# The mixer's output projection: plain float32 products, or two float32r terms of each operand

## The chip, the cores and the metric

One core of one Trainium2 chip runs the whole program in one launch. The metric is the device time of one execution in microseconds; the numbers given are medians of several runs. A profiled execution has its own time, and its span reaches from the first to the last instruction.

## The reference, cut to what matters

Two transformer-like blocks over 1024 tokens of width 1024, in float32. The part that matters here is the end of the first block's token mixer and what follows it:

```
merged = sigmoid(ga_p) * y_a + sigmoid(gb_p) * y_b      # [1024 tokens, 1024]
y      = merged @ w_out                                 # [1024, 1024] @ [1024, 1024]
x      = x + g_m * y                                    # g_m: a gain row from the condition
h2     = modulate(rmsnorm(x, norm_ffn_w), sh_f, sc_f)
x      = x + g_f * moe_expert_choice(h2, ...)           # 16 experts pick 128 tokens each
```

The experts' choice needs the router's logits of all tokens, so no expert can start before the last token of `x` is normalised. The second block (attention, a recurrence, a feed-forward) follows.

## The kernel before, in words

Each engine has its own program, a list of stages written out by hand, and semaphores order the engines against each other: an instruction's `done(name, key)` is what another engine's `wait_ge(at(name, key))` waits for. `end("merge", engine)` is the last instruction that the engine counts in that stage. There is no planner; what stands first in an engine's program runs first. The on-chip memory is one arena of float32 columns, and each stage lays its tiles over those of earlier stages.

Most products of the kernel take each operand as a sum of two float32r terms (`Parts`): `high` is a copy to float32r, which rounds, made by ScalarE; `low` is the rest, `value - high`, made by VectorE. `products` (L419) then issues three matmuls for each pair of operands: high with high, low with high, high with low. `plain` (L428) issues one matmul in float32 for each pair; the profile shows each of those as two records.

The stages in question, in order:

- *Merge* (`pe_merge`, L1479). The tokens stand along the free axis. Weights come tile by tile, are split into two terms (`act_merge_weight` L1401, `dve_merge_weight` L1408) and multiplied with `products`. ScalarE takes the sigmoid of a gate from PSUM (L1438), VectorE multiplies it with the branch and adds (L1469, L1473) into `merged`, eight feature tiles of 1024 tokens. The 4 MB of `w_out` are loaded on SyncE's queue in the middle of this stage (`sp_merge`).
- *Out* (L1512 to 1587). `pe_out` goes through eight tiles of 128 tokens, and for each through two halves of 512 output columns; a half is the sum of eight float32 matmuls in one PSUM bank. For each tile VectorE (`dve_out`) multiplies both halves with the gain row (L1577), adds `x` (L1581), and, after ScalarE's square with accumulation (L1561) and square root (L446), normalises (L1586). `x` comes in two alternating buffers; SyncE (`sp_out`) stores a tile, stores its normalised form and reloads the buffer. Ahead of that SyncE issues four weight tiles of the first expert and the gain row.
- *Route* (`pe_route`, L1592). Transposes all normalised tokens after the last one, multiplies with the router, and VectorE picks the tokens of each expert. Then come the experts.

`out_gone` makes a lane wait until the other engines are through with the merge.

Of the kernel before, what the change touches and what calls it, by code (L numbers as in the profile page):

```python
# [5 lines left out]
F32 = mybir.dt.float32  # L6
# [3 lines left out]
ALU = mybir.AluOpType  # L10
ACT = mybir.ActivationFunctionType
AX = mybir.AxisListType

P = 128
D = 1024
T = 1024
DT = D // P
TT = T // P
BANK = 512
# [30 lines left out]
HT, RING_A, CUT_A, HT_HIGH, YB = 0, 8192, 12288, 16384, 24576  # L50
VV, RAW, UNIT, KRT, SALL, VCTX = 28672, 32768, 39936, 46080, 47104, 48128
BSB, WST, S0, KC = 49152, 49664, 50176, 50432
MERGE_PARTS, MERGE_RING, MERGE_TMP, OT_HIGH, OT_LOW, UT_HIGH, MERGED = (
    RING_A, RING_A + 4096, (RING_A + 7168, 49152), RAW, 36864, VV, 40960)
WOUT, GM_ROW, XT = OT_HIGH, YB + 2048, YB

VALUES, VALUES_HIGH, SV, SV_HIGH = 40960, 36864, 34816, 38912
ADA_FIRST = (RING_A + 4096, YB, 40960, 45056)
# [52 lines left out]
    "pe_second": ("h1_turned", "second_mm", "h3_turned"),  # L111
    "act_keys": ("keys_c", "keys", "feature_high", "sv_high"),
    "act_parts_high": ("lru_high", "att_high", "w_out2_high"),
    "act_squares": ("residual_squares", "second_squares", "out_squares"),
    "act_tiles_high": ("merge_high", "h1_high", "h3_high"),
    "dve_tiles_low": ("merge_low", "h1_low", "h3_low"),
# [15 lines left out]
class Events:  # L132
# [16 lines left out]
    def at(self, name, *key):  # L149
        if self.counted:  # L150
            return self.values[name, key]
        return None, 0
# [70 lines left out]
class Memory:  # L223
# [72 lines left out]
    def mixer(self):  # L296
        by_tile = lambda at, n, k: self.view(at, n).rearrange("p (k t) -> p k t", k=k)
        small = self.small
        self.masks_f = self.view(RING_A, 15 * P)
        self.x_tok, self.ctx_tok, self.junk = by_tile(VV, TT * D, TT), by_tile(RING_A + 2048, 2 * D, 2), self.view(39424, D)  # L300
        self.silu_c = small[:, 0:16].rearrange("p (k s) -> p k s", s=2)
        self.mod_v = self.mod[:, :].rearrange("p (j s) -> p j s", s=2)
        self.ada_rows = self.view(KC, BANK)[0:2, :]
        self.mix_scale = small[:, 32:48].rearrange("p (j s) -> p j s", s=2)
        self.low, self.span = small[:, 48:56], small[:, 72:80]

        self.hT, self.hcT = by_tile(HT, DT * T, DT), by_tile(YB, DT * CTX, DT)
        self.h = [self.split(f"h{k}", HT_HIGH + T * k, T, apart=HT + T * k) for k in range(DT)]
        self.hc = self.split("hc", YB + DT * CTX, DT * CTX, apart=YB).rearrange("p (k t) -> p k t", k=DT)
        by_rows = lambda name, high, low: [self.split(f"{name}{r}", high + 2048 * r, 2048, apart=low + 2048 * r)  # L310
                                           for r in range(2)]
        self.values_raw, self.values_w = self.view(VALUES, 4096), by_rows("values_w", VALUES_HIGH, VALUES)
        self.sv_raw, self.sv_w = self.view(SV, 4096), by_rows("sv_w", SV_HIGH, SV)
        self.v, self.vctx = by_tile(VV, TT * WIDTH, TT), by_tile(VCTX, 2 * WIDTH, 2)

        self.o = [self.v[:, :, h * P:(h + 1) * P] for h in range(HEADS)]
        self.sgu_rows = by_tile(RAW, GROUPS * P, GROUPS)
        self.sgu_wT, self.sgu_bias = by_tile(WST, GROUPS * P, GROUPS), self.view(BSB, GROUPS * P)
        self.uT = by_tile(YB, GROUPS * T, GROUPS)

        self.q = [self.view(RAW + 3584 * i, T) for i in range(2)]
        self.f = [[self.view(RAW + 3584 * i + T * (d + 1), T) for d in range(2)] for i in range(2)]
        self.fc = [[self.view(RAW + 3584 * i + 3 * T + CTX * d, CTX) for d in range(2)] for i in range(2)]
        self.key = [self.view(UNIT + 3072 * d, T) for d in range(2)]
        self.query = [self.view(UNIT + 3072 * d + 1024, T) for d in range(2)]
        self.score = [self.view(UNIT + 3072 * d + 2048, NCH * CHUNK) for d in range(2)]
        self.key_c = [self.view(KC + CTX * d, CTX) for d in range(2)]
        self.krt, self.states = by_tile(KRT, NCH * P, NCH), by_tile(SALL, NCH * P, NCH)
        self.s0 = [self.view(S0 + P * d, P) for d in range(2)]
        self.feature_slots = [self.view(RING_A + 1024 * i, 1024) for i in range(4)]  # L330
        self.feature_w = [self.split(f"feature_w{i}", CUT_A + 2048 * i, 1024) for i in range(2)]
        self.feature_at = []
        for h in range(HEADS):
            self.feature_at += [COL_Q + h * P, COL_FF + h * P, COL_FB + h * P]
        self.feature_at += [COL_U + g * P for g in range(GROUPS)] + [COL_G + h * P for h in range(HEADS)]

        self.merge_slots = [self.view(MERGE_RING + 1024 * i, 1024) for i in range(3)]
        self.merge_w = [self.split(f"merge_w{i}", MERGE_PARTS + 2048 * i, T) for i in range(2)]
        apart = lambda name, high, low, n: [self.split(f"{name}{i}", high + i * T, T, apart=low + i * T)
                                            for i in range(n)]  # L340
        self.hT_cut, self.oT_cut = self.h, apart("oT_", OT_HIGH, OT_LOW, HEADS)
        self.uT_cut = apart("uT_", UT_HIGH, YB, GROUPS)
        self.merged = by_tile(MERGED, DT * T, DT)
        self.merge_tmp = [self.view(at, T) for at in MERGE_TMP]
        self.w_out = by_tile(WOUT, DT * D, DT)
        self.gain_rows = self.view(S0, 256)[0:DT, :]
        self.ffn_scale, self.ffn_shift = small[:, 96:104], self.mod_v[:, 3 * DT:4 * DT, 0]
        self.xn = by_tile(HT, TT * D, TT)
        self.xt = [self.view(XT + 1024 * i, D) for i in range(2)]
        self.gm_row, self.gf_row = self.view(GM_ROW, D), self.view(GF_ROW, D)  # L350
# [77 lines left out]
def plain(pe, out, pairs):  # L428
    for n, (a, b) in enumerate(pairs):
        mm = pe.e.matmul(out, a, b, start=(n == 0), stop=(n == len(pairs) - 1))  # L430
    return mm
# [12 lines left out]
def act_root(act, m, sums, *key):  # L444
    act.wait_ge(*m.at("row_mean", *key))
    act.e.activation(sums, sums, ACT.Sqrt).then_inc(*act.done("row_root", *key))  # L446
# [1065 lines left out]
def out_gone(m, lane):  # L1512
    for name in ("pe", "act", "dve"):
        lane.wait_ge(*m.at("end", "merge", name))
# [26 lines left out]

def pe_out(m, pe):
    at = m.at
    pe.wait_ge(*at("w_out_in"))
    for t in range(TT):
        for half in range(2):
            b = (2 * t + half) % 8
            pe.claim(b)
            if t == 0 and half == 0:
                pe.wait_ge(*at("end", "merge", "dve"))  # L1550
            plain(pe, m.bank(b), [(m.merged[:, k, t * P:(t + 1) * P], m.w_out[:, k, half * BANK:(half + 1) * BANK])
                                  for k in range(DT)]).then_inc(*pe.done("mixer_mm", t, half))
            pe.hold(b, 1, "mixer_gained", t, half)
    pe.end("out")


def act_out(m, act):
    sums = m.small[:, 104:112]
    for t in range(TT):
        act.wait_ge(*m.at("residual", t))  # L1560
        act.e.activation(m.xn[:, t, :], m.xt[t % 2], ACT.Square, accum_out=sums[:, t:t + 1]  # L1561
                         ).then_inc(*act.done("residual_squares", t))
        act_root(act, m, sums[:, t:t + 1], "residual", t)
    act.end("out")


def dve_out(m, dve):
    at = m.at
    sums = m.small[:, 104:112]
    out_gone(m, dve)  # L1570
    dve.wait_ge(*at("gm_row_in"))
    for t in range(TT):
        xn = m.xn[:, t, :]
        for half in range(2):
            cols = slice(half * BANK, (half + 1) * BANK)
            dve.wait_ge(*at("mixer_mm", t, half))
            dve.e.tensor_tensor(xn[:, cols], m.bank((2 * t + half) % 8), m.gm_row[:, cols], ALU.mult  # L1577
                                ).then_inc(*dve.done("mixer_gained", t, half))
        dve.wait_ge(*at(f"x_again_in_{t % 2}", t))
        dve.wait_ge(*dve.turn)  # L1580
        dve.e.tensor_tensor(m.xt[t % 2], m.xt[t % 2], xn, ALU.add).then_inc(*dve.done("residual", t))  # L1581
        dve.wait_ge(*at("residual_squares", t))
        dve_mean(dve, sums[:, t:t + 1], D, "residual", t)
        dve_inverse(dve, m, sums[:, t:t + 1], "residual", t)
        dve.wait_ge(*dve.turn)
        dve.e.tensor_scalar(xn, m.xt[t % 2], sums[:, t:t + 1], None, ALU.mult).then_inc(*dve.done("x_normed", t))  # L1586
    dve.end("out")


# [1556 lines left out]
```

## Time and profile before

| | |
|---|---|
| time, median of 3 runs | 3784.34 us (3781.74 to 3785.61) |
| the profiled execution | 3779.79 us, span 3778.4 us |
| mean granted TensorE clock | 0.962 of full speed |
| busy: PE, DVE, ACT, POOL | 3467.6, 2110.9, 1580.3, 658.4 us |
| the stage in question, first matmul to last | 1038.0 to 1147.5 us |
| its matmul records | 256, median 593 ns |

All times of the trace count from the start of the span. PE is TensorE's matmuls, PEld its weight loads, DVE is VectorE, ACT ScalarE, POOL GpSimd, SP SyncE. Matmuls are pipelined: a record's duration is longer than the distance from one start to the next. The granted clock is the share of full speed (1.00, 2.4 GHz) that the chip allowed TensorE; 0.50 is 1.2 GHz.

### The profile page before, as it was taken

Reading aid. Unit: us, or ns where it says so; the run is one execution under the profiler, and the core shown is the slowest. Engines: PE = TensorE matmul, PEld = TensorE weight load, DVE = VectorE, ACT = ScalarE, POOL = GpSimd, SP = SyncE. Lnnn points to the kernel's source line nnn. Section 1 sums busy time; section 2 is a strip of 40 time slices with the busy share of each in tenths; the row PEclk is TensorE's granted clock in tenths of the full one; section 3 lists DMA queues with packets and bytes.
Section 4 is the critical chain, followed back from the end, with each engine's and each line's share of the span. In section 5 each row is a group of like instructions: output and inputs, shape, how many; then the busy total and the mean of one; then the engine's idle time right before and its main releaser. Section 6 shows DMA issues by size and latency. Waiting matters only on the chain. (4 is left out here: it accounts for less than half of the span.)

```text
span 3778.4 us, 39305 instructions
## 1 busy us (share of the span) xinstructions
PE 3467.6 (92%) x16562; PEld 2780.1 (74%) x16562; DVE 2110.9 (56%) x2217; ACT 1580.3 (42%) x1563; POOL 658.4 (17%) x312
## 2 busy tenths in 40 slices
PE   7988898899994899999999997697998999999997
PEld 4877785478741688888888886575777788888886
DVE  3256661322224788888888887558883333332333
ACT  3111111221101677777777775336773221221221
POOL 0322211000000233433333332014100010010010
PEclk9999999999997899999999999898999999999999
DMA  5100004212041899999999998200101111111111
GB/s 189 47 18 17 18 12 139 78 46 95 23 161 67 305 382 389 385 385 386 383 389 385 385 387 289 73 28 1 45 1 45 45 51 50 45 50 51 46 49 67
DMA packets 316305, 567.55 MB, mean 150 GB/s; under 512 B 14956, under 2 KB 115296, under 8 KB 316128
## 3 DMA queue, kind: packets, MB, share of 16 engines
q1 hardware_dynamic: 311520, 548.24, 40.0%
q0 software_dynamic: 4608, 16.78, 1.7%
q8 instruction: 131, 2.15, 0.2%
q14 instruction: 46, 0.38, 0.0%
HBM read 539.81 MB, written 25.17 MB: 150 GB/s over the span
## 5 line engine op out<-in xcount | busy, mean ns | idle before, releaser
L1756 DVE TENSOR_TENSOR expert_w_low<-arena,expert_w_high 128x2048 fp32r<-128x2048 f32 x336 | 836.9, 2527 | 131.5 <-ACT expert_w_high L1749 131.5
L1749 ACT ACTIVATE expert_w_high<-arena 128x2048 fp32r<-128x2048 f32 x384 | 736.3, 1918 | 244.8 <-PE psum L423 202.1
L423 PE MATMUL psum<-expert_w_high,xsT_high 128*128 128x512 f32 x1024 | 404.4, 395 | 6.9 <-DVE xsT_low L1917 6.9
L423 PE MATMUL psum<-expert_w_low,xsT_high 128*128 128x512 f32 x1024 | 400.3, 391 | 0.0
L423 PE MATMUL psum<-expert_w_high,xsT_low 128*128 128x512 f32 x1024 | 399.7, 390 | 0.0
L2897 DVE TENSOR_TENSOR ffn_w_low<-arena,ffn_w_high 128x1024 fp32r<-128x1024 f32 x70 | 85.8, 1226 | 485.9 <-ACT ffn_w_high L2891 485.9
L1756 POOL TENSOR_TENSOR expert_w_low<-arena,expert_w_high 128x2048 fp32r<-128x2048 f32 x48 | 233.3, 4861 | 581.7 <-ACT expert_w_high L1749 581.7
L423 PE MATMUL psum<-h3T_high,ffn_w_low 128*128 128x512 f32 x736 | 286.7, 390 | 0.0
L423 PE MATMUL psum<-h3T_high,ffn_w_high 128*128 128x512 f32 x736 | 286.7, 390 | 0.0
L423 PE MATMUL psum<-h3T_low,ffn_w_high 128*128 128x512 f32 x736 | 286.7, 390 | 0.0
L436 PE MATMUL psum<-ident,arena 128*128 128x128 f32 (+2 forms) x1328 | 190.9, 282 | 103.5 <-DVE arena L1676 37.7
L436 PEld LDWEIGHTS psum<-ident,arena 128*128 128x128 f32 (+2 forms) x1328 | 155.8, 146 | 153.8 <-DVE arena L1676 38.2
L2891 ACT ACTIVATE ffn_w_high<-arena 128x1024 fp32r<-128x1024 f32 x70 | 74.3, 1061 | 427.5 <-PE psum L423 427.5
L423 PEld LDWEIGHTS psum<-expert_w_high,xsT_high 128*128 128x128 f32 x1024 | 192.9, 188 | 45.6 <-issue 7.3
L423 PEld LDWEIGHTS psum<-expert_w_low,xsT_high 128*128 128x128 f32 x1024 | 192.6, 188 | 40.7
L423 PEld LDWEIGHTS psum<-expert_w_high,xsT_low 128*128 128x128 f32 x1024 | 193.0, 188 | 38.7
L423 PE MATMUL psum<-expert_w_high,hidT_high 128*128 128x512 f32 x512 | 202.5, 395 | 0.0
L423 PE MATMUL psum<-expert_w_low,hidT_high 128*128 128x512 f32 x512 | 199.9, 390 | 0.0
L423 PE MATMUL psum<-expert_w_high,hidT_low 128*128 128x512 f32 x512 | 199.6, 390 | 0.0
L3009 POOL TENSOR_TENSOR actT_low<-arena,actT_high 128x1024 fp32r<-128x1024 f32 x24 | 57.5, 2395 | 654.7 <-ACT actT_high L2933 654.7
L423 PEld LDWEIGHTS psum<-h3T_high,ffn_w_high 128*128 128x128 f32 x736 | 138.2, 188 | 28.7
L423 PEld LDWEIGHTS psum<-h3T_high,ffn_w_low 128*128 128x128 f32 x736 | 138.3, 188 | 28.6
(392 smaller groups left out, 7040.4 us busy)
## 6 DMA issues: line engine op xcount, KB each, us to landing
arena<-in_expert_w_gate SPq DMA_DIRECT2D x128, 1024.0 KB, 8.2
arena<-in_expert_w_up SPq DMA_DIRECT2D x128, 1024.0 KB, 8.4
arena<-in_expert_w_down SPq DMA_DIRECT2D x128, 1024.0 KB, 8.6
arena<-in_w_up SPq DMA_DIRECT2D x48, 512.0 KB, 3.9
arena<-in_w_in SPq DMA_DIRECT2D x44, 512.0 KB, 3.8
arena<-in_ada_w SPq DMA_DIRECT2D x16, 1024.0 KB, 5.3
arena<-in_w_down SPq DMA_DIRECT2D x24, 512.0 KB, 3.9
arena<-in_ada_w SPq DMA_DIRECT2D x4, 2048.0 KB, 15.3
```

What stands on the lines that cost most here:

```text
L423: mm = pe.e.matmul(out, x, y, start=(first and n == 0 and k == 0), stop=(last and n == len(pairs) - 1 and k == 2))
L436: tr = pe.e.transpose(out, in_, m.ident[0:in_.shape[0], 0:in_.shape[0]])
L1749: act.e.activation(m.expert_w[n % CUTS].high, m.staged[n % 8], ACT.Copy).then_inc(*act.done("expert_high", n))
L1756: lane.e.tensor_tensor(m.expert_w[n % CUTS].low, m.staged[n % 8], m.expert_w[n % CUTS].high.bitcast(F32), ALU.subtract).then_inc(*lane.don ...
L2891: act.e.activation(ffn_cut(m, n).high, ffn_slot(m, n), ACT.Copy).then_inc(*act.done("ffn_w_high", n))
L2897: dve.e.tensor_tensor(ffn_cut(m, n).low, ffn_slot(m, n), ffn_cut(m, n).high.bitcast(F32), ALU.subtract).then_inc(*dve.done("ffn_w_low", n))
L3009: pool.e.tensor_tensor(m.actT[f].low, m.conv[up_number(g, f, 1) % 3], m.actT[f].high.bitcast(F32), ALU.subtract).then_inc(*pool.done("act_ ...
```

## The change

The merged tokens and `w_out` are split into two float32r terms, and the output projection is made with `products`, three matmuls for each pair, in place of one float32 matmul. The weight's eight blocks (of 128 rows) get a high part each in the memory that held the normalised input, and their low parts replace the weight in place. The tokens' parts have three slots that the tiles take in turn.

ScalarE copies, in this order: tile 0, weight block 0, tile 1, blocks 1 to 5, tile 2, blocks 6 and 7; VectorE subtracts in the same order. The remaining tiles are split in the loop over tiles: tile t + 3 after tile t is normalised, ScalarE's copy also behind tile t's last product. TensorE makes tiles 0 and 1 side by side: four banks, and for each weight block the products of both tiles and both halves; from tile 2 on it goes half by half as before. The wait for `w_out`'s landing stands on ScalarE instead of TensorE.

```diff
--- before.py
+++ after.py
@@ -53,6 +53,7 @@
 MERGE_PARTS, MERGE_RING, MERGE_TMP, OT_HIGH, OT_LOW, UT_HIGH, MERGED = (
     RING_A, RING_A + 4096, (RING_A + 7168, 49152), RAW, 36864, VV, 40960)
 WOUT, GM_ROW, XT = OT_HIGH, YB + 2048, YB
+MERGED_CUT = ((VV, VV + 1024), (VV + 2048, VV + 3072), (YB + 3072, 49152))
 
 VALUES, VALUES_HIGH, SV, SV_HIGH = 40960, 36864, 34816, 38912
 ADA_FIRST = (RING_A + 4096, YB, 40960, 45056)
@@ -111,6 +112,8 @@
     "pe_second": ("h1_turned", "second_mm", "h3_turned"),
     "act_keys": ("keys_c", "keys", "feature_high", "sv_high"),
     "act_parts_high": ("lru_high", "att_high", "w_out2_high"),
+    "act_out_high": ("merged_high", "w_out_high"),
+    "dve_out_low": ("merged_low", "w_out_low"),
     "act_squares": ("residual_squares", "second_squares", "out_squares"),
     "act_tiles_high": ("merge_high", "h1_high", "h3_high"),
     "dve_tiles_low": ("merge_low", "h1_low", "h3_low"),
@@ -343,6 +346,8 @@
         self.merged = by_tile(MERGED, DT * T, DT)
         self.merge_tmp = [self.view(at, T) for at in MERGE_TMP]
         self.w_out = by_tile(WOUT, DT * D, DT)
+        self.w_out_cut = apart("w_out_", HT_HIGH, WOUT, DT)
+        self.merged_cut = [self.split(f"merged{i}", high, D, apart=low) for i, (high, low) in enumerate(MERGED_CUT)]
         self.gain_rows = self.view(S0, 256)[0:DT, :]
         self.ffn_scale, self.ffn_shift = small[:, 96:104], self.mod_v[:, 3 * DT:4 * DT, 0]
         self.xn = by_tile(HT, TT * D, TT)
@@ -1541,26 +1546,64 @@
 
 def pe_out(m, pe):
     at = m.at
-    pe.wait_ge(*at("w_out_in"))
-    for t in range(TT):
+
+    def product(t, half, k):
+
+        x = m.merged_cut[t % 3].rearrange("p (k c) -> p k c", k=DT)
+        pe.wait_ge(*at("merged_low", t))
+        pe.wait_ge(*at("w_out_low", k))
+        mm = products(pe, m.bank((2 * t + half) % 8), [(x[:, k, :], m.w_out_cut[k][:, half * BANK:(half + 1) * BANK])],
+                      first=(k == 0), last=(k == DT - 1))
+        if k == DT - 1:
+            mm.then_inc(*pe.done("mixer_mm", t, half))
+            pe.hold((2 * t + half) % 8, 1, "mixer_gained", t, half)
+
+    pe.wait_ge(*at("end", "merge", "dve"))
+    pe.claim(0, 4)
+    for k in range(DT):
+        for t in range(2):
+            for half in range(2):
+                product(t, half, k)
+    for t in range(2, TT):
         for half in range(2):
-            b = (2 * t + half) % 8
-            pe.claim(b)
-            if t == 0 and half == 0:
-                pe.wait_ge(*at("end", "merge", "dve"))
-            plain(pe, m.bank(b), [(m.merged[:, k, t * P:(t + 1) * P], m.w_out[:, k, half * BANK:(half + 1) * BANK])
-                                  for k in range(DT)]).then_inc(*pe.done("mixer_mm", t, half))
-            pe.hold(b, 1, "mixer_gained", t, half)
+            pe.claim((2 * t + half) % 8)
+            for k in range(DT):
+                product(t, half, k)
     pe.end("out")
+
+
+def act_merged(m, act, t):
+
+    if t >= 3:
+        act.wait_ge(*m.at("mixer_mm", t - 3, 1))
+    act.e.activation(m.merged_cut[t % 3].high.rearrange("p (k c) -> p k c", k=DT), m.merged[:, :, t * P:(t + 1) * P],
+                     ACT.Copy).then_inc(*act.done("merged_high", t))
+
+
+def dve_merged(m, dve, t):
+    dve.wait_ge(*m.at("merged_high", t))
+    x = m.merged_cut[t % 3].rearrange("p (k c) -> p k c", k=DT)
+    dve.e.tensor_tensor(x.low, m.merged[:, :, t * P:(t + 1) * P], x.high.bitcast(F32), ALU.subtract
+                        ).then_inc(*dve.done("merged_low", t))
 
 
 def act_out(m, act):
     sums = m.small[:, 104:112]
+    for name in ("pe", "dve"):
+        act.wait_ge(*m.at("end", "merge", name))
+    act_merged(m, act, 0)
+    act.wait_ge(*m.at("w_out_in"))
+    for k in range(DT):
+        act.e.activation(m.w_out_cut[k].high, m.w_out[:, k, :], ACT.Copy).then_inc(*act.done("w_out_high", k))
+        if k in (0, 5):
+            act_merged(m, act, 1 + k // 5)
     for t in range(TT):
         act.wait_ge(*m.at("residual", t))
         act.e.activation(m.xn[:, t, :], m.xt[t % 2], ACT.Square, accum_out=sums[:, t:t + 1]
                          ).then_inc(*act.done("residual_squares", t))
         act_root(act, m, sums[:, t:t + 1], "residual", t)
+        if t + 3 < TT:
+            act_merged(m, act, t + 3)
     act.end("out")
 
 
@@ -1568,6 +1611,13 @@
     at = m.at
     sums = m.small[:, 104:112]
     out_gone(m, dve)
+    dve_merged(m, dve, 0)
+    for k in range(DT):
+        dve.wait_ge(*at("w_out_high", k))
+        dve.e.tensor_tensor(m.w_out_cut[k].low, m.w_out[:, k, :], m.w_out_cut[k].high.bitcast(F32), ALU.subtract
+                            ).then_inc(*dve.done("w_out_low", k))
+        if k in (0, 5):
+            dve_merged(m, dve, 1 + k // 5)
     dve.wait_ge(*at("gm_row_in"))
     for t in range(TT):
         xn = m.xn[:, t, :]
@@ -1584,6 +1634,8 @@
         dve_inverse(dve, m, sums[:, t:t + 1], "residual", t)
         dve.wait_ge(*dve.turn)
         dve.e.tensor_scalar(xn, m.xt[t % 2], sums[:, t:t + 1], None, ALU.mult).then_inc(*dve.done("x_normed", t))
+        if t + 3 < TT:
+            dve_merged(m, dve, t + 3)
     dve.end("out")
```

## Rows read from the trace of the kernel before

**Rows 1.** page, section 1: busy time and share of the span by engine
```profile
...
PE 3467.6 (92%) x16562; PEld 2780.1 (74%) x16562; DVE 2110.9 (56%) x2217; ACT 1580.3 (42%) x1563; POOL 658.4 (17%) x312
...
```

**Rows 2.** instructions of L430, whole kernel: ns min/median/max, first and last start
```profile
...
L430 PE MATMUL psum<-arena x256: 592/593/668, 1038.0 to 1147.5; 128*128 128x512 f32 x128
...
```

**Rows 3.** busy (count) by engine in three stretches, clock, DMA share, GB/s
```profile
...
1038.00:1148.15 110.15, 110.11 (x256) 48.65 (x256) 26.27 (x43) 10.75 (x22) 0.00 (x0) 1.00 0.40 148
1035.28:1038.01 2.73, 0.00 (x1) 0.03 (x1) 2.44 (x2) 0.00 (x0) 0.00 (x0) 1.00 0.00 0
...
1180.00:1231.00 51.00, 7.82 (x38) 3.19 (x36) 38.20 (x89) 4.00 (x4) 0.00 (x0) 0.63 0.00 0
...
```

**Rows 4.** timeline, end of merge: start, us, engine, line, operation
```profile
...
1024.23 0.39 PE L423 MATMUL psum<-uT_high,merge_w_high 128*128 128x512 f32 x1
...
1034.89 0.39 PE L423 MATMUL psum<-uT_low,merge_w_high 128*128 128x512 f32 x1
...
1036.64 1.22 DVE L1473 TENSOR_TENSOR arena<-arena 128x1024 f32<-128x1024 f32 x1
...
1038.01 0.67 PE L430 MATMUL psum<-arena 128*128 128x512 f32 x1 [2.73 <-DVE arena L1473]
```

**Rows 5.** groups by line, 1020 to 1180 us: busy us, mean ns, idle before
```profile
...
L423 PE MATMUL psum<-uT_high,merge_w_high 128*128 128x512 f32 x16 | 6.2, 390 | 0.0
...
L446 ACT ACT_TABLE_LOAD x1 | 1.3, 1283 | 0.0
...
```

**Rows 6.** groups by line and form, 700 to 1036 us
```profile
...
L1405 ACT ACTIVATE merge_w_high<-arena 128x1024 fp32r<-128x1024 f32 x24 | 25.3, 1060 | 201.9 <-PE psum L423 196.1 <-issue 5.8
...
L1430 ACT ACTIVATE oT_high<-arena 128x1024 fp32r<-128x1024 f32 x4 | 3.9, 1042 | 0.0
...
```

**Rows 7.** timeline, start of the merge
```profile
...
768.87 2.00 ACT L1405 ACTIVATE merge_w_high<-arena 128x1024 fp32r<-128x1024 f32 x2 [5.78 <-issue]
...
770.06 2.36 DVE L1410 TENSOR_TENSOR merge_w_low<-arena,merge_w_high 128x1024 fp32r<-128x1024 f32 x2 [1.35 <-ACT merge_w_high L1405]
...
771.34 0.80 PE L423 MATMUL psum<-h_high,merge_w_high 128*128 128x512 f32 x1 [4.69 <-DVE merge_w_low L1410]
...
```

**Rows 8.** TensorE in five stretches behind idle times; last row: all five
```profile
...
1248.22:1251.10 2.88, 2.88 (x7) 0.50 1.05 387
...
2866.37:2872.48 6.11, 6.11 (x14) 0.50 0.83 302
...
sum 21.87, PE 21.86; mean PE 4.37
```

**Rows 9.** timeline of TensorE, start of the second block's output projection
```profile
...
2866.37 0.77 PE L423 MATMUL psum<-w_out_high,attT_high 128*128 128x512 f32 x1 [6.73 <-DVE w_out_low L2759]
2866.94 0.63 PE L423 MATMUL psum<-w_out_high,attT_low 128*128 128x512 f32 x1
...
2871.20 0.63 PE L423 MATMUL psum<-w_out_low,attT_high 128*128 128x512 f32 x1
...
```

**Rows 10.** timeline, end of the mixer's output to the routing
```profile
...
1148.15 0.69 DVE L1577 TENSOR_TENSOR arena<-psum,arena 128x512 f32<-128x512 f32 x1 [6.18 <-PE psum L430]
1148.95 1.23 DVE L1581 TENSOR_TENSOR arena<-arena 128x1024 f32<-128x1024 f32 x1
...
1150.21 1.06 ACT L1561 ACTIVATE arena<-arena 128x1024 f32<-128x1024 f32 x1 [12.16 <-DVE arena L1581]
...
1152.91 0.45 PE L436 MATMUL psum<-ident,arena 128*128 128x128 f32 x1 [4.79 <-DVE arena L1586]
```

**Rows 11.** DMA issues, 900 to 1160 us: KB each, median us to landing
```profile
...
arena<-in_w_out SPq DMA_DIRECT2D x1, 4096.0 KB, 13.8
...
arena<-in_x SPq DMA_DIRECT2D x8, 512.0 KB, 4.1
x_after_mixer<-arena SPq DMA_DIRECT2D x8, 512.0 KB, 2.6
...
arena<-gain_rows SPq DMA_DIRECT2D x1, 512.0 KB, 13.5
```

## The prediction

> **What bounds the kernel now.** I read the page's engine totals first, then the instructions of the plain product, then a table by stage, then the timeline at both ends of the stage. TensorE is busy for 92% of the span [rows 1]; the reader is to see there only that anything which TensorE does alone is likely to count. The output projection is 256 matmul records, because each of its 128 float32 matmuls shows as two, and they follow one another from 1038.01 us on [rows 2]. The table by stage shows what sets its length: between the first matmul and VectorE's first instruction on the last half tile, 110.15 us, TensorE is busy for 110.11 us, VectorE for 26.27 and ScalarE for 10.75, at full clock (1.00) [rows 3]. So the stage is TensorE's alone. Its start is set by VectorE: the last sum of the merge begins at 1036.64, lasts 1.22, and the first matmul follows at 1038.01 [rows 4]. Its end hangs on a chain of small steps, from the gain on the last half tile at 1148.15 to the first transpose of the routing at 1152.91 [rows 10]. Behind that the next stage waits for nothing older: from 1180 to 1231 the DMA share is 0.00, while VectorE is busy for 38.20 of 51 us [rows 3], so whatever the stage gives back moves all that follows.
>
> **Part 1, the products: 22.9 us less.** Removed: 128 matmuls of 128x512 in float32. Added: 384 of the kind that the merge uses, 128x512 in float32r with a weight load each. The merge's last 48 (two feature tiles, two halves, four blocks, three terms) run from the start at 1024.23 to that at 1034.89 [rows 4], and the group by line has 16 of each term [rows 5]: 10.66 / 47 = 0.2268 us from one to the next, although the single record lasts 0.39. That is the pace at full clock, with no gap for weight loads. New stream: 383 x 0.2268 + 0.39 = 87.3 us with the 0.04 us to VectorE; old: 1148.15 - 1038.01 = 110.1. The difference is 22.9. Where the two forms differ in operands only (which tile is stationary), I see nothing that changes the pace: contiguous 128-column stationary and 512-column moving pieces in both. The bounds are 22.5 and 23.2, from the rounding of the starts.
>
> Here a rule of the Trainium skill says something else. FP8 and Floating Point Precision, section TensorE Precision Notes, counts true FP32 as four passes through the array. Three passes for four would take a quarter off the 110.1 us, 27.5 us, and the stage would gain 4.6 us more than in my sum. This trace does not quite agree: an old matmul takes 109.5 / 255 x 2 = 0.859 us [rows 2], so a quarter is 0.215, and a float32r product takes 0.2268. The measurement decides.
>
> **Part 2, the start: 3.5 us more.** Before, TensorE starts 0.15 us after VectorE's last sum. Now ScalarE must first copy tile 0 of the merged tokens to its high part, VectorE subtracts, then VectorE subtracts for weight block 0 (its copy runs meanwhile), and only then TensorE may start. The same sequence stands at the merge's start: ScalarE's two copies begin at 768.87 (2.00 us for both), VectorE's two subtractions at 770.06 (2.36 for both), and TensorE starts 0.06 us after the first [rows 7]. Here it needs both: 1.19 + 2.36 + 0.06 = 3.61 us from ScalarE's start, which I set 0.03 us after 1037.86, as ScalarE starts 0.03 us behind VectorE's addition in [rows 10] (1148.95 + 1.23 = 1150.18 against 1150.21). So 1041.5 against 1038.01: 3.5 us. The input has strides here; the merge's copies of the same shape and kind (1.042 us) take no more than its weight copies (1.060) [rows 6], so I bound the term by 3.3 and 4.3 (two more hand-overs of the 0.2 to 0.4 us class).
>
> **Part 3, the clock: 2.1 us more.** TensorE's idle time grows from 2.73 us [rows 3], with the clock at 1.00 through it, to about 6.2. In this trace dense float32r work that begins after a longer idle time begins at 0.50, the lower level (1.2 GHz): after 4.69 us [rows 7], after 6.73 us [rows 9]. I measured five such starts; from the first product on, the low level holds for 2.88 us in the shortest, 6.11 in the longest and 4.37 in the mean [rows 8]. At that level a product takes (2871.20 - 2866.94) / 10 = 0.426 us [rows 9], so a stretch of 4.37 us does the work of 4.37 x 0.2268 / 0.426 = 2.32 and loses 2.05. Bounds: the shortest stretch loses 1.3, the longest 2.9; zero if the clock doesn't fall (a rival below).
>
> **Part 4, the splits behind the start: nothing.** ScalarE has 11 copies up front (three tiles, eight weight blocks) of about 1.0 us, VectorE 11 subtractions of 1.18 to 1.23. VectorE's last is done about 1037.9 + 1.2 + 11 x 1.23 = 1052.6. Each weight block feeds 12 products, 2.7 us at full clock; VectorE needs 1.23 per block, or 2.46 where a tile comes between. So TensorE hides them; without that cover the 11 subtractions would cost 13.5 us. In program order VectorE gets tile 0, block 0, tile 1, block 1: TensorE's second group of six wants tile 1 1.23 us after it started and has 1.36 us (2.6 at low clock) of work till then. Queued behind VectorE's splits is the gain on tile 0, which cannot start before its product is done, some 24 us after the start; before, it sat waiting for the gain row, issued at 1040.31, 13.5 us to landing [rows 11].
>
> **Part 5, the five later tile splits: nothing.** They stand behind the normalisation of tile t, for tile t + 3. Per tile the chain from the gain on the second half to what follows the normalisation is 1152.91 - 1148.15 = 4.76 us [rows 10], and the subtraction adds 1.23, with ScalarE's copy beside the normalisation. TensorE has two tiles, 2 x 10.9 us, to do meanwhile. Tightest is the beginning, since tiles 0 and 1 end within 1.4 us of each other: tile 3's parts are there about 7 us after, tile 4's about 13, wanted after 10.9 and 21.8. The x tiles come in two buffers: store 2.6 us, reload 4.1 [rows 11], with the chain some 9 us for a reuse every two tiles, against 21.8. At the end nothing is added: tiles 5 to 7 have no successor, so the 4.76 us behind the last sum stay.
>
> **Part 6, what moves.** The wait for the weight's landing goes from TensorE to ScalarE; the 4 MB took 13.8 us [rows 11] and were there a hundred microseconds before, so nothing. Claiming four banks at once costs nothing, as the merge's readers of these banks are through before VectorE's last sum. SyncE issues the same transfers in the same order. Table loads: one stands in the whole stretch beside eight squares and roots [rows 5]; if each of the five later copies forced reloads of 1.28 us, they would lie in part 5's slack.
>
> **Sum.** -22.9 + 3.5 + 2.1 = -17.3 us. The profiled execution, 3779.79 us (1.4 more than its span), would become 3762.5. The runs' median, 3784.34, stands 4.55 above that execution; I carry the difference over: 3767.0.
>
> **The rivals.** *The clock stays up.* The start costs 3.5 alone, -19.4: 3764.9. For it: the 2.73 us before pass at 1.00. Against it: all five starts are low, one of them after 4.69 us. *Four passes count as the skill's page says*: -22.0 by the old rate's quarter, 3762.4; the merge's starts speak against it. *The gain is swallowed behind the stage*: the routing or the experts wait for something that does not move, and the time stays near 3784, or with part of the gain 3775. For it: behind the routing stand gathers and weights that come by DMA. Against it: the DMA engines stand empty for 51 us before that [rows 3], so nothing there is still on its way. *The ring of three tiles runs dry* (the slower side): tiles 3 to 7 each wait for their split, because the chain of gain, addition, square, root, normalisation and the reload of x is longer than two tiles of TensorE's work. Five waits as long as the tail's 4.76 us, each with a clock fall of 2.05, are 34 us: 3801. It eats the whole gain from 3.5 us a wait with its fall. Against it: the chain would have to grow from about 6 us to over 21.8.
>
> **How the numbers follow.** The forecast has 0.79, the clock staying up 0.09, the four passes 0.02, the swallowed gain 0.07, the dry ring 0.03. The forecast's own bounds (start 3.3 to 4.3, clock 1.3 to 2.9) make -18.6 to -15.3, that is 3765.7 to 3769.0; the runs before scatter by 3.9 us, and the clock's next starts, in the routing, may fall some 2 us otherwise. I give 3759 to 3776: it takes in the first three cases and a part of the fourth. A change of under 0.2% (7.6 us) can't be told from none: faster 0.90 (the first three, less a little for scatter), same 0.07, slower 0.03.
>
> **What would show it.** In the changed kernel: 384 products of 128x512 in the stage, 0.227 us from start to start once the clock is at 1.00; the first one about 3.6 us after VectorE's last sum of the merge; three to six microseconds at 0.50 behind it; no idle time of TensorE over 0.3 us between the first product and the last; the gain on the last half tile about 93 us after the merge's last sum ended, where before it was 110.3; then again some 4.8 us to the first transpose. The prediction is wrong if TensorE waits at tiles 3 to 7, if blocks of the first two tiles wait for VectorE, or if the routing and the experts take longer than before by more than a clock's start.

## The result, and the profile after

The changed kernel takes 3762.38 us (median of 5 runs, 3757.39 to 3765.67), the kernel before 3781.74 in the same group of runs (3781.54 to 3785.61): a ratio of 0.9945, 95% interval 0.9931 to 0.9960. Predicted were 3767.0 us and a range of 3759 to 3776. The profiled execution of after takes 3763.50 us, that of before 3779.79.

One measure is used below for all kernels: *the stretch*, from the end of VectorE's last sum of the merge to the first transpose of the routing. Before it is 1152.91 - (1036.64 + 1.22) = 115.05 us [rows 4, 10], after 1137.47 - (1038.10 + 1.23) = 98.14: 16.9 us less. The timeline of the kernel after, at both ends of the stage (start, us, engine, line, operation, idle time and its releaser):

```profile
...
1038.10 1.23 DVE L1478 TENSOR_TENSOR arena<-arena 128x1024 f32<-128x1024 f32 x1
1039.42 1.06 ACT L1579 ACTIVATE merged_high<-arena 128x1024 fp32r<-128x1024 f32 x1 [12.44 <-DVE arena L1478]
...
1040.58 1.23 DVE L1586 TENSOR_TENSOR merged_low<-arena,merged_high 128x1024 fp32r<-128x1024 f32 x1 [1.25 <-ACT merged_high L1579]
...
1041.72 1.22 DVE L1617 TENSOR_TENSOR w_out_low<-arena,w_out_high 128x1024 fp32r<-128x1024 f32 x1
...
1043.09 0.77 PE L428 MATMUL psum<-w_out_high,merged_high 128*128 128x512 f32 x1 [6.34 <-DVE w_out_low L1617]
...
```

```profile
...
1132.71 0.69 DVE L1627 TENSOR_TENSOR arena<-psum,arena 128x512 f32<-128x512 f32 x1 [4.75 <-PE psum L428]
...
1137.47 0.87 PE L441 MATMUL psum<-ident,arena 128*128 128x128 f32 x3 [4.79 <-DVE arena L1636]
...
```

At the start a chain now stands where before there were 0.15 us [rows 4]: ScalarE's copy of tile 0, VectorE's two subtractions, and TensorE's first product 3.76 us after the merge's last sum, with 6.34 us of idle time ahead of it. At the end the last gain and the 4.76 us behind it are as before [rows 10]. The busy time (count) of the engines in the stage, in TensorE's pause ahead of it, and in 51 us of the routing (us, then PE, PEld, DVE, ACT, POOL, clock, DMA share, GB/s):

```profile
...
1043.09:1132.71 89.62, 89.58 (x384) 73.66 (x384) 41.92 (x57) 22.38 (x35) 0.00 (x0) 0.97 0.47 174
1036.75:1043.09 6.34, 0.00 (x1) 0.03 (x1) 4.96 (x5) 3.67 (x4) 0.00 (x0) 0.84 0.38 114
1164.56:1215.56 51.00, 7.82 (x38) 3.21 (x36) 38.21 (x89) 4.00 (x4) 0.00 (x0) 0.63 0.00 0
...
```

TensorE is still the stage's only bound, 89.58 of 89.62 us, with 384 products in place of 256 records [rows 3]; VectorE went from 26.27 to 41.92 us, and it still fits beside. The routing is what it was: 38.21 us of VectorE and no transfers. The granted clock of TensorE (columns as above, TensorE alone):

```profile
...
1042.00:1043.00 1.00, 0.00 (x0) 0.50 1.04 408
1043.00:1044.00 1.00, 0.92 (x2) 0.50 1.04 404
...
1047.00:1048.00 1.00, 1.00 (x4) 0.53 1.07 393
1048.00:1049.00 1.00, 1.00 (x6) 1.00 1.05 385
...
```

The clock is at 0.50 until about 1047.9 and at 1.00 from then on. The counts take in products that reach over a slice's edge; the pace is read from the starts.

### The profile page after: what moved, and what is told of

Its sections match the earlier page's. It is cut to its first block and busy times, and to the rows that moved or that the text cites. A ratio compares the mean times of both kernels' runs of the same rounds, so it can differ in the third digit from the quotient of the medians.

```text
span 3762.2 us, 39601 instructions
## 1 busy us (share of the span) xinstructions
PE 3445.6 (92%) x16690; PEld 2804.0 (75%) x16690; DVE 2129.4 (57%) x2233; ACT 1595.8 (42%) x1579; POOL 658.3 (17%) x312
## 5 line engine op out<-in xcount | busy, mean ns | idle before, releaser
L428 PEld LDWEIGHTS psum<-h3T_low,ffn_w_high 128*128 128x128 f32 x736 | 138.2, 188 | 28.6
```

The source lines that it names most:

```text
L428: mm = pe.e.matmul(out, x, y, start=(first and n == 0 and k == 0), stop=(last and n == len(pairs) - 1 and k == 2))
```

## The experiments

| run | what differs from after | median us (runs) | median of before in its group | ratio (95%) | stretch us |
|---|---|---|---|---|---|
| b0_before | the kernel before again | 3775.78 (1) | 3774.53 | | 115.05 |
| r0_after | nothing | 3759.70 (5) | 3779.38 | 0.9949 (0.9936 to 0.9962) | 98.16 |
| r1_after | nothing | 3758.36 (5) | 3776.86 | 0.9950 (0.9936 to 0.9964) | 98.14 |
| e1_filler | TensorE's pause filled | 3763.43 (5) | 3779.38 | 0.9955 (0.9942 to 0.9968) | 95.85 |
| e2_tile_by_tile | no tiles side by side | 3763.02 (5; a sixth took 13900.93) | 3779.38 | 0.9955 (0.9942 to 0.9968) | 101.24 |
| e3_splits_twice | five splits doubled | 3759.69 (1) | 3774.53 | | 98.14 |
| e4_one_term | one product of three | 3725.50 (1) | 3774.53 | | 63.07 |
| e6_two_slots | two slots, not three | 3777.74 (1) | 3774.53 | | 106.73 |
| e5_split_ahead | splits in the merge | 3755.74 (5) | 3779.38 | 0.9935 (0.9923 to 0.9948) | 89.25 |
| e8_split_ahead_again | the same | 3755.89 (5) | 3776.86 | 0.9946 (0.9933 to 0.9960) | 89.24 |
| e7_ahead_and_filler | and a filler at the end | 3748.60 (5) | 3776.86 | 0.9924 (0.9911 to 0.9938) | 89.25 |

The ratio is estimated from all runs of both kernels and need not be the quotient of the two medians. The stretch is the measure that separates the theories; whole times scatter by several microseconds, and the paragraph on b0 shows where. A second measure is *the remainder*, from the first transpose to the end of the span, in code that is the same in all kernels: 2624.7 us in after (3762.2 - 1137.47), r0 and r1, 2625.5 and 2625.1 in before and b0.

**b0_before and r0_after: what is exact, and what scatters.** No edit.

> The kernel before, looked at once more. Theory (the stage is exact, what scatters lies elsewhere): 115.0 us from the merge's last sum to the first transpose, within 0.3, whatever the whole execution takes; the merge's last sum itself ends some microseconds earlier or later than at 1037.86 us. Rival (the stage scatters as much as the whole time does): 115 plus or minus 2 or more.

> The changed kernel once more, as the base of the others. Theory (22.9 us less in the products, 3.5 more at the start, 2.1 more for the clock): 16 to 18 us under the kernel before; TensorE idle for 6.3 us ahead of the first product, then 3 to 6 us at granted clock 0.50, then one product every 0.227 us to the end. Rival (something behind the stage gives or takes several us as well): the median moves by 20 us or more, or the routing and the experts have another length than before.

The timeline of the kernel before in its second profile (b0), the last sum and the first transpose:

```profile
...
1033.11 1.23 DVE L1473 TENSOR_TENSOR arena<-arena 128x1024 f32<-128x1024 f32 x1
...
```

```profile
...
1149.39 1.94 PE L436 MATMUL psum<-ident,arena 128*128 128x128 f32 x8 [4.80 <-DVE arena L1586]
```

1149.39 - 1034.34 = 115.05, to the hundredth what the first profile gave, and the three profiles of after give 98.14, 98.16 and 98.14. The rival is out for the stage. r0's median is 19.7 us under before, past the 16 to 18 expected and just short of its rival's 20. But the remainder differs by 0.8 us at most between the two kernels, so nothing behind the stage gives or takes several microseconds. What scatters is the start of the stage: the last sum ends at 1037.86 and 1034.34 in two profiles of the same kernel, and over all kernels between 1032.95 (e5) and 1043.39 (e6), though the code ahead is the same (in e5, e7 and e8 but for the merge's last 12 us). The two timelines below show one place, TensorE's first work behind a wait for the last part of a weight, in r0_after and in e6_two_slots, whose programs differ only far behind it:

```profile
...
645.02 6.26 PE L528 MATMUL psum<-arena,small 128*2 128x512 f32 x8 [6.45 <-DMA arena<-in_ada_w]
...
```

```profile
...
653.99 6.29 PE L528 MATMUL psum<-arena,small 128*2 128x512 f32 x8 [6.64 <-DMA arena<-in_ada_w]
...
```

Nine microseconds apart at 650 us, without a change. Of the stretches ahead, that from 240 to 600 us has a granted clock of 0.93 in r0 and 0.91 in e6; that this is the cause was not tried.

**e1_filler: the price of the clock.**

```diff
+    pe.claim(0, 4)
+    for n in range(7):
+        pe.e.matmul(m.bank(0), m.ident[:, :], m.vec[:, :], start=True, stop=True)
     pe.wait_ge(*at("end", "merge", "dve"))
-    pe.claim(0, 4)
```

> TensorE multiplies the identity with a table of vectors into a free bank seven times (7 x 0.86 = 6.0 us) where it was idle for 6.3 us; nothing else changes, and the bank is overwritten. Theory (the idle time lets the clock fall, which costs 4.8 us x 0.47 = 2.3): the clock stays at 1.00, the first product stands where it stood, the stage ends 2.3 us earlier, 2.3 us under the changed kernel. Rival (the first products are slow because four expert tiles land in memory at the same time, DMA share 1.05): no change, the first products stay at 0.43 us.

TensorE's clock in three single microseconds (the pause, the first products, and four microseconds later), then its first product, then the first transpose and the second group of the router's products:

```profile
...
1036.00:1037.00 1.00, 1.00 (x4) 1.00 0.69 217
1038.00:1039.00 1.00, 0.91 (x4) 1.00 1.05 408
...
1042.00:1043.00 1.00, 1.00 (x6) 1.00 1.05 387
...
```

```profile
...
1038.09 0.47 PE L428 MATMUL psum<-w_out_high,merged_high 128*128 128x512 f32 x1 [0.34 <-DVE w_out_low L1619]
...
```

```profile
...
1130.19 1.94 PE L441 MATMUL psum<-ident,arena 128*128 128x128 f32 x8 [4.79 <-DVE arena L1638]
...
1140.16 1.89 PE L1659 MATMUL psum<-arena 128*16 128x512 f32 x4 [1.29 <-ACT arena L1692]
...
```

The same two in r0_after:

```profile
...
1132.51 1.94 PE L441 MATMUL psum<-ident,arena 128*128 128x128 f32 x8 [4.80 <-DVE arena L1636]
...
1141.36 1.89 PE L1657 MATMUL psum<-arena 128*16 128x512 f32 x4 [1.29 <-ACT arena L1690]
...
```

The clock stays at 1.00 and the first product stands 3.75 us behind the last sum, as in r0_after, with a DMA share of 1.05 beside it as there. The stretch is 95.85, 2.31 less. So in the stage the clock costs 2.3 us, and landing transfers cost nothing: the rival is out. The whole time does not get the 2.3 us that were expected of it (3763.43 against 3759.70), and scatter is not the only reason. The profiles of e1 and r0 have the merge's last sum end at the same time (1034.34 and 1034.35) and the same span (3757.2 us), so the remainder is 2.3 us longer in e1 (2627.0 against 2624.7): all of the gain is given back. 1.1 us of that goes at the start of the routing, where the second group begins 9.97 us behind the first transpose in e1 and 8.85 in r0. The clock is at 0.50 there from about 1128.3 to 1138.6 us in e1, and from 1131.9 to 1138.7 in r0. The other 1.2 us go later; why the low level lasts longer in e1 was not tried.

**e2_tile_by_tile: what the side by side order is worth.**

```diff
-    pe.claim(0, 4)
-    for k in range(DT):
-        for t in range(2):
-            for half in range(2):
-                product(t, half, k)
-    for t in range(2, TT):
+    for t in range(TT):
```

> The first two tiles are no longer made side by side; TensorE goes tile by tile and half by half from the start, all splits stay. Theory (side by side order is what hides the eight weight splits): the first half tile is paced by VectorE, whose last weight split ends 10.1 us after the first product; 360 products of 0.227 us are then still to come, so the stage ends 3.3 us later than in the changed kernel. Rival (the splits are hidden in any order): 0. Second rival (the pauses bring the clock down again): 5 us or more.

The timeline of this kernel: the first product, VectorE's last two weight subtractions, and the products that waited for them; then the clock:

```profile
...
1044.17 0.77 PE L428 MATMUL psum<-w_out_high,merged_high 128*128 128x512 f32 x1 [6.34 <-DVE w_out_low L1612]
...
1051.90 2.35 DVE L1612 TENSOR_TENSOR w_out_low<-arena,w_out_high 128x1024 fp32r<-128x1024 f32 x2
...
1053.16 0.50 PE L428 MATMUL psum<-w_out_high,merged_high 128*128 128x512 f32 x1 [0.31 <-DVE w_out_low L1612]
...
1054.30 0.50 PE L428 MATMUL psum<-w_out_high,merged_high 128*128 128x512 f32 x1 [0.17 <-DVE w_out_low L1612]
...
```

```profile
...
1051.00:1052.00 1.00, 1.00 (x3) 0.50 1.04 385
1052.00:1053.00 1.00, 0.86 (x3) 0.79 1.07 393
1053.00:1054.00 1.00, 0.83 (x3) 1.00 1.06 414
...
```

The stretch is 101.24, 3.1 more than in after (3.3 expected): the first half tile ends with VectorE's last block, 10 us after its first product. The clock does not fall again, but it comes up only at about 1052.4, 8 us after the first product. From the last block's first product at 1054.30 to the gain on the last half tile (1141.67 - 4.76) there are 82.6 us, and the 363 products that are left need 363 x 0.2268 = 82.3 at full clock. So the low clock fell into time in which VectorE set the pace anyway, and the second rival's 5 us don't come.

**e3_splits_twice, e4_one_term, e6_two_slots: what hides the five later splits.** The edits: for tiles 3 to 7 a second copy and a second subtraction to the same values; one product in place of three; two slots.

```diff
 e4 (product)
-        mm = products(pe, m.bank((2 * t + half) % 8), [(x[:, k, :], m.w_out_cut[k][:, half * BANK:(half + 1) * BANK])],
-                      first=(k == 0), last=(k == DT - 1))
+        mm = pe.e.matmul(m.bank((2 * t + half) % 8), x.high[:, k, :], m.w_out_cut[k].high[:, half * BANK:(half + 1) * BANK],
+                         start=(k == 0), stop=(k == DT - 1))
 ...
 e6 (act_merged; the slots' numbers and the loops likewise)
-    if t >= 3:
-        act.wait_ge(*m.at("mixer_mm", t - 3, 1))
+    if t >= 2:
+        act.wait_ge(*m.at("mixer_mm", t - 2, 1))
 ...
```

> Tiles 3 to 7 are copied twice by ScalarE and subtracted twice by VectorE, to the same values. Theory (these five splits lie beside TensorE's products and cost nothing): from the merge's last sum to the routing's first transpose 98.2 us, as in the changed kernel (within 0.5), TensorE without idle time. Rival (they stand in the chain that TensorE waits for): 1.2 us more for each of five tiles, 6 us, or 11 us with ScalarE's copies.

> Only high with high is multiplied in the output projection, 128 products instead of 384; both low products are left out, while all splits stay. Theory (TensorE alone sets the stage, the others lie some way below it): VectorE becomes the bound; its weight splits end 13.9 us after the merge's last sum, the gain row lands after 16.1, then eight tiles of 6.4 us with a split and 5.1 without, plus one table load: about 64.5 us in place of 98.2, 33 to 34 less; 30 less if TensorE stays at the low clock (16 products of 0.43 us are 6.8 a tile). Rival (the reload of x or the stores are nearly as slow as TensorE was): 75 us or more, with VectorE waiting for x.

> The tokens' parts have two slots instead of three: tile t + 2 is split behind the normalisation of tile t. Theory (the chain from a tile's last product to the next split is about 7 us, hidden by the one spare tile only at the pair at the start, later by the tile in between): TensorE waits 7 us ahead of tile 2, the clock falls and costs 2.3 more, no wait at tiles 3 to 7: the stretch from the merge's last sum to the first transpose takes 107.5 us, 9.3 more than 98.2. Rival (two slots are enough): 98.2. Rival of the slower side (the chain outlasts a tile everywhere): waits at every tile from 2 on, 120 us or more.

e3, groups by line over the stage (busy us, mean ns, idle before and its releaser); the two other groups of products have no idle time:

```profile
...
L428 PE MATMUL psum<-w_out_high,merged_high 128*128 128x512 f32 x128 | 50.9, 398 | 6.3 <-DVE w_out_low L1626 6.3
...
L1592 DVE TENSOR_TENSOR merged_low<-arena,merged_high 128x1024 fp32r<-128x1024 f32 x13 | 15.9, 1224 | 6.9 <-ACT merged_high L1580 6.7
...
```

Thirteen subtractions in place of eight, and TensorE has no idle time but that ahead of its first product; the stretch stays at 98.14. The later five splits are free.

e4, the stretch of its tile loop (columns as above), and TensorE's waits in it (total, times, longest):

```profile
...
1049.00:1095.00 46.00, 27.89 (x103) 20.70 (x101) 32.59 (x51) 15.50 (x27) 0.00 (x0) 0.89 0.68 250
...
```

```profile
...
PE psum L1555 <- DVE merged_low L1586: 10.3, 5, 3.6
...
```

With a third of the products the stage is 63.07 us long, 1.4 under what was expected, and TensorE is busy for 27.89 of 46 us and waits for all five later splits. So there were 35 us between TensorE and the next bound, the chain of VectorE and ScalarE per tile. The one transfer that VectorE waits for in the stage is the gain row, 0.8 us: the rival is out.

e6, TensorE's first product of tile 2, and the clock around it:

```profile
...
1077.21 0.76 PE L428 MATMUL psum<-w_out_high,merged_high 128*128 128x512 f32 x1 [5.75 <-DVE merged_low L1586]
...
```

```profile
...
1075.00:1076.00 1.00, 0.00 (x0) 0.94 0.00 0
1076.00:1077.00 1.00, 0.00 (x0) 0.50 0.32 127
...
1082.00:1083.00 1.00, 1.00 (x4) 0.65 0.00 0
...
```

There is one wait, ahead of tile 2, and none later. It is 5.75 us, not 7: I had counted from tile 0's last product, but TensorE still makes tile 1's then. The clock falls in it and is up again at about 1082.6; the stretch is 106.73, 8.6 more: 5.75 of waiting and, as what is left, 2.8 of clock. The third slot is worth that at the pair, and the slower-side rival (waits at each tile) does not come even with two slots.

**e5_split_ahead, e8 and e7: a version that beats both.** In the merge's last unit the normalised input is read no more once its two gate products are through, so its memory takes the weight's high parts and parts of tiles 0 and 1 while VectorE and ScalarE are idle. The diff shows ScalarE's copies in the merge; VectorE's subtractions follow them, and the last parts of both tiles stand behind the merge's last sum.

```diff
+EARLY_CUT = ((HT + 4096, HT + 5120), (HT + 6144, HT + 7168))
+EARLY = 6
 ...
 act_merge, behind the last gate
+    act.wait_ge(*at("w_out_in"))
+    act_w_out(m, act, 0)
+    act.wait_ge(*at("branch_sum", DT - 2, 1))
+    for t in range(2):
+        act_early(m, act, t, 0)
+    for k in range(1, DT):
+        act_w_out(m, act, k)
 ...
 pe_out
-    pe.wait_ge(*at("end", "merge", "dve"))
 ...
 pe_out, end (e7 only)
+    pe.claim(0)
+    for n in range(5):
+        pe.e.matmul(m.bank(0), m.ident[:, :], m.vec[:, :], start=True, stop=True)
```

> All weight blocks are copied by ScalarE, and blocks 0 to 2 subtracted by VectorE, during the merge's last unit, whose last products no longer read the normalised input; of tiles 0 and 1 the first six feature tiles are split there too, in memory of their own, and only the last two behind the merge's last sum. TensorE starts the output's products without waiting for that sum. Theory (start and clock cost what they cost only because the splits stand behind the sum): no idle time of TensorE, clock 1.00, the stage ends 6.3 + 2.3 = 8.6 us earlier than in the changed kernel, 25 us under the kernel before. Rival (the splits push the merge's last two sums back, which PSUM banks and the last parts wait for): the gain is under 4 us, with waits of TensorE at the seventh block or at tile 2.

> The changed kernel again, to be compared in time with the two others of this group. Theory: 98.2 us from the merge's last sum to the routing's first transpose, whatever the start of the stage, which has come between 1034 and 1043 us in code that is the same; the median between 3757 and 3764.

> The kernel with splits ahead in the merge's last unit, once more. Theory: 89.3 us for that stretch, 8.9 under the changed kernel, and a median 6 to 10 us under it. Rival (the gain is given back in the routing and the experts): the stretch is 89.3 but the median no more than 4 us under the changed kernel.

> As the one before, and behind TensorE's last product five float32 matmuls of the identity into a free bank (5 x 0.86 = 4.3 us) fill most of the 4.8 us in which TensorE waits for the last tile's normalisation. Theory (that idle time too lets the clock fall, and the routing begins at 0.50): the first eight transposes take 1.1 us in place of 1.94, the first four logit products 1.9 in place of 3.6, and the second group of these begins about 7 us behind the first transpose in place of 9.8: 2.7 us less. Rival (the short transposes do not hold the clock): the clock is at 0.50 by the first or second group all the same, under 1 us.

e5, TensorE at the seam of the two stages, and VectorE's last sum with the last parts of tiles 0 and 1:

```profile
...
1029.97 0.39 PE L431 MATMUL psum<-uT_low,merge_w_high 128*128 128x512 f32 x1
1030.20 0.39 PE L431 MATMUL psum<-w_out_high,early_high 128*128 128x512 f32 x1
1030.43 0.39 PE L431 MATMUL psum<-w_out_high,early_low 128*128 128x512 f32 x1
...
```

```profile
...
1031.72 1.23 DVE L1523 TENSOR_TENSOR arena<-arena 128x1024 f32<-128x1024 f32 x1
...
1034.20 0.75 DVE L1472 TENSOR_TENSOR early_low<-arena,early_high 128x256 fp32r<-128x256 f32 x2
...
```

The output's first product follows the merge's last by 0.23 us, before VectorE's last sum has even begun, and the last features are there some 11 us before the seventh block wants them. The merge's last sum ends 2.98 us behind the start of its last product in e5 as in r0, so the early splits did not push it back: the rival is out. Without idle time and with the clock at 1.00 the stretch is 89.25, 8.9 less than in after (8.6 expected). e8 repeats it. The medians show less: 4.0 and 2.5 us under the changed kernel, with intervals that overlap. For e8, 6 to 10 were expected, and the sign of its rival (4 at most) is what came. In the profiles the remainder is 2627.2 us in both e5 and e8 against 2624.7, so 2.5 of the 8.9 us are given back behind the stage, as in e1, 1.0 of them at the start of the routing. That leaves 6.4; why the medians show still less is not settled.

e8 and e7, TensorE at the start of the routing (in e7 the filler first):

```profile
...
1124.18 1.94 PE L444 MATMUL psum<-ident,arena 128*128 128x128 f32 x8 [4.79 <-DVE arena L1676]
1127.50 3.60 PE L1697 MATMUL psum<-arena 128*16 128x512 f32 x4 [1.38 <-ACT arena L1730]
...
1134.02 1.89 PE L1697 MATMUL psum<-arena 128*16 128x512 f32 x4 [1.29 <-ACT arena L1730]
...
```

```profile
...
1122.11 4.45 PE L1618 MATMUL psum<-vec,ident 128*128 128x512 f32 x10
1127.07 1.06 PE L444 MATMUL psum<-ident,arena 128*128 128x128 f32 x8 [0.50 <-DVE arena L1679]
1129.51 1.89 PE L1700 MATMUL psum<-arena 128*16 128x512 f32 x4 [1.38 <-ACT arena L1733]
...
1133.72 1.89 PE L1700 MATMUL psum<-arena 128*16 128x512 f32 x4 [1.29 <-ACT arena L1733]
...
```

The second group of the router's products begins 9.84 us behind the first transpose in e8, 6.65 in e7: 3.2 us less (2.7 expected), with the transposes at 1.06 in place of 1.94 and the first products at 1.89 in place of 3.60. Against the changed kernel, where it begins after 8.86, it is 2.2. The alternating transposes and 16-column products ran at 1.00 from 1120 to 1160 us in e7: the rival is out. The remainder is 2623.7 us in e7, 1.0 less than in r1, and the stretch 8.9 less, so the profiles give 9.9. The median, 3748.60 (3747.20 to 3752.13), is 9.8 under the changed kernel in the same group (3757.82 to 3759.84), with no overlap of the runs, and 28.3 under the kernel before.

## Why the prediction was right

- **Products (part 1).** Forecast 87.3 us for the new stream at full clock. e1, whose clock doesn't fall, gives 1130.19 - 4.76 - 1038.09 = 87.34. The old stream was 110.14, so the term is 22.8. By the four passes that the Trainium skill (FP8 and Floating Point Precision, section TensorE Precision Notes) counts, the estimate would have been 82.6; the merge's starts were the better price. (The four-pass rival's -22.0 is -21.9 by its own terms.)
- **The start (part 2).** Forecast 3.5, measured 3.76 - 0.15 = 3.6. The merge's own start was the right model, ScalarE's strided copy included (1.06). The hand-overs between the engines took 0.09, 0.10 and 0.15 us; no run shows here the 0.2 to 0.4 that the upper bound allowed for each.
- **The clock (part 3).** Forecast 2.05, measured 2.3 in the stage by e1. The low level held for 4.9 us, inside the five stretches read before.
- **The splits (parts 4 and 5).** Forecast nothing. e3 shows it for the later five, e2 shows what hides the first eight (3.1 us), and e4 shows the room, 35 us.
- **The rest (part 6).** The tail is 4.76 as before, the routing begins as it did (its second group 8.86 us behind the first transpose, 8.91 before), and the stage has one table load, as before.
- **The sum.** -22.8 + 3.6 + 2.3 = -16.9, the stretch's own difference; forecast -17.3. The profiled executions differ by 16.3: the stage starts 1.5 us later in that of after, and the remainder is 0.8 shorter.
- **What is off.** The medians differ by 19.4, 19.7 and 18.5 in the three groups, so the time came out 4.6 below the forecast: 2.6 of it because the median of before came out lower in this group than in the first runs, 2.0 beyond that. The profiles account for 16.9 in the stretch and 0.4 to 0.8 behind it; 0.8 to 2.4 us of the medians' differences are left. The intervals (from 0.4% to 0.7%) hold 16.9, and the start of the stage scatters by more than what is left in unchanged code, but all three groups lie on the same side: whether it is chance is open. That the time lies inside the range owes something to the range's width; the sum itself is borne out by the stretch.

Of the rivals, the clock that stays up was made in e1 and e5 and is not what the changed kernel does; the changed kernel's gain was not swallowed behind the stage (a remainder of 2624.7 us against 2625.1 and 2625.5), though what e1, e5 and e8 add to it is, in whole or in part; the ring runs dry only with fewer products (e4) or, once, with two slots (e6).

## What to carry to other kernels

A change that is worth 17 us in one stage is read in that stage, between two events that stand in both programs; the whole time scatters by half as much. What follows the stage must be read as well: e1's 2.3 us were given back there in full, in unchanged code. Where a bound engine gets cheaper work that must be prepared, the preparation of the first piece and the clock behind the longer pause are part of the price: here 5.9 us of 22.8. Both go out of the stage when the preparation starts in the stage before (2.5 us of the 8.9 come back behind it, unless the pause at the end is filled too, as in e7), where memory and idle engines are found by asking which operand is read for the last time.

## What the runs showed of the hardware

- The float32r product's pace, 0.227 us at full clock, held to 0.1 us over 384 products (e1: 87.34 us against 87.3 from the merge's pace) while the expert's tiles landed at a DMA share of 1.05. VectorE busy for 48 us (e3) in place of 42 (after) did not lengthen the stretch.
- Four idle times of TensorE behind dense work: 2.73 us passed at 1.00 [rows 3], while 4.79, 5.75 (e6) and 6.34 ended at 0.50. Filling the 6.34 (e1) and the 4.79 (e7) with products that nobody reads, on a free bank, kept 1.00.
- Code ahead of an edit differs by up to 10 us from run to run (1032.95 to 1043.39 us at the merge's last sum). Code behind it takes the same time to 0.1 us in three profiles of one kernel (2624.7), but 2.3 to 2.5 us longer in e1, e5 and e8, which change only what stands ahead of it; a level of 0.50 that holds longer at the routing's start is the part of it that was read.
